# First projection stage computed by quarters of k, with the norm weight folded into the split, and a new order of all stages

**Profiler page.** The page is one execution under the profiler, slowest core; times in us unless marked ns, Lnnn a source line. Parts: engine busy times, 40 slices in busy tenths (PEclk is TensorE's granted clock), DMA queues, the critical chain, the costliest instruction groups (busy, mean ns, idle before and its releaser), DMA issues.

```text
span 377.4 us, 6792 instructions; the slowest of 8 cores (370.6 to 377.4 us)
## 1 busy us (share of the span) xinstructions
PE 354.4 (94%) x2478; PEld 333.0 (88%) x2478; DVE 242.1 (64%) x645; ACT 219.4 (58%) x438; POOL 157.2 (42%) x127
## 2 busy tenths in 40 slices
PE   6699999999999999999999999999999999949992
PEld 5599988999999999999889999999988898839881
DVE  3898759645366555433726773554886987855865
ACT  3569882654485356323337464454676769947953
POOL 0004544500574536420055023654617259736990
PEclk9699999999999999999999999999999999996997
DMA  7999820606522265105413460427697689990301
GB/s 200 317 330 331 224 75 5 220 4 150 156 89 81 23 133 155 30 0 164 117 57 111 121 125 10 133 43 199 172 243 174 183 221 259 257 332 23 125 17 56
DMA packets 19985, 53.42 MB, mean 142 GB/s; under 512 B 5472, under 2 KB 7520, under 8 KB 19952
## 3 DMA queue, kind: packets, MB, share of 16 engines
q1 hardware_dynamic: 19808, 52.96, 50.8%
q10 hardware_dynamic: 144, 0.03, 0.0%
HBM read 51.64 MB, written 0.56 MB: 138 GB/s over the span
## 4 chain that ended last, share of the span: by engine, by line
PE 81%; DMA 9%; DVE 4%; ACT 3%; issue 1%; SPq 1%; DVEq 0%; ACTq 0%
PE J L721 58%; PE PV L1108 6%; PE T L1015 6%; PE S L1084 5%; DMA WRRAW<-in_w_out 3%; DMA WRAW<-in_w_in 3%; DMA WVFRAW<-in_w_first 3%; PE S L721 2%; PE T L721 2%; DVE L L1160 1%; PE PV L1122 1%; PE PV L1379 1%; PE PV L721 1%; DVE KX L858 1%; ACT W L627 1%
## 5 line engine op out<-in xcount | busy, mean ns | idle before, releaser
L632 POOL TENSOR_TENSOR W<-WRAW,W 128x1024 fp32r<-128x1024 f32 x45 | 108.1, 2419 | 139.7 <-ACT W L627 139.3
L721 PE MATMUL J<-W,hT 128*128 128x256 f32 x792 | 104.8, 289 | 0.9 <-DVE W L632 0.8
L721 PE MATMUL J<-hT,W 128*128 128x512 f32 (+2 forms) x576 | 101.1, 331 | 0.0
L721 PEld LDWEIGHTS J<-W,hT 128*128 128x128 f32 x792 | 99.5, 195 | 1.5 <-DVE W L632 1.0
L721 PEld LDWEIGHTS J<-hT,W 128*128 128x128 f32 x576 | 88.3, 189 | 7.2
L627 ACT ACTIVATE W<-WRAW 128x1024 fp32r<-128x1024 f32 x48 | 49.4, 1054 | 4.9 <-DMA WRAW<-in_w_in 4.8
L1020 ACT ACTIVATE PT<-T 128x512 fp32r<-128x512 f32 (+2 forms) x56 | 24.6, 486 | 25.3 <-PE T L1015 21.3
L1128 ACT ACTIVATE L<-L,negm 128x640 f32<-128x640 f32 (+2 forms) x24 | 23.3, 970 | 22.5 <-DVE negm L1160 22.5
L808 ACT ACTIVATE KX<-J 64x512 fp32r<-64x512 f32 (+1 forms) x32 | 16.8, 526 | 28.1 <-DVE J L735 27.9
L1024 DVE TENSOR_TENSOR PT<-T,PT 128x512 fp32r<-128x512 f32 (+2 forms) x56 | 28.6, 546 | 2.6 <-ACT PT L1020 2.4
L632 POOL TENSOR_TENSOR WR<-WRRAW,WR 128x1024 fp32r<-128x1024 f32 x11 | 26.1, 2397 | 8.0 <-ACT WR L627 8.0
(11 more groups left out here) (192 smaller groups left out, 549.8 us busy)
## 6 DMA issues: line engine op xcount, KB each, us to landing
WRAW<-in_w_in SPq DMA_DIRECT2D x48, 512.0 KB, 6.6
WRRAW<-in_w_out SPq DMA_DIRECT2D x16, 512.0 KB, 7.2
xt<-in_xt SPq DMA_DIRECT2D x8, 512.0 KB, 12.0
XN<-in_x_rows SPq DMA_DIRECT2D x8, 512.0 KB, 12.0
BIAS_B<-cum_forget SPq DMA_DIRECT2D x8, 512.0 KB, 6.7
HK<-in_ext_bias SPq DMA_DIRECT2D x8, 192.0 KB, 4.1
WVFRAW<-in_w_first SPq DMA_DIRECT2D x4, 264.0 KB, 10.2
X<-in_x_rows SPq DMA_DIRECT2D x2, 512.0 KB, 6.7
```

The costliest lines, as they stand in the source:

```text
L632: eng.tensor_tensor(parts[LO], raw, parts[HI].bitcast(F32), ALU.subtract)\
L721: mm = nc.tensor.matmul(bank_of(gr)[:, 0:width(gr)], lhsT, rhs, start=(m == 0), stop=(m == per - 1))
```

**Starting point.**

| What | Before |
|---|---|
| Median time of three runs | 384.12 us |
| Span of the profiled execution, slowest core (core 1) | 377.4 us |
| Spans of the eight cores | 370.6 to 377.4 us |
| TensorE matmul busy (PE) | 354.4 us, 94% |
| VectorE (DVE) / ScalarE (ACT) / GpSimd (POOL) busy | 242.1 / 219.4 / 157.2 us |
| Share of TensorE on the chain that ended last | 81% |
| Moved by DMA | 53.42 MB, mean 142 GB/s |
| DMA rate in 0 to 10 us / 10 to 20 us / 20 to 30 us / 30 to 38.5 us | 199 / 326 / 334 / 323 GB/s |

**Computes.**

```python
def rms_norm(x, g):
    y = xf * lax.rsqrt(jnp.mean(xf * xf, axis=-1, keepdims=True) + NORM_EPS)
    return (y * g.astype(jnp.float32)).astype(x.dtype)

def layer_ab(x, norm_g, w_in, rel_bias, f_bias, w_out):
    h = rms_norm(x, norm_g)
    proj = h @ w_in
    qa, ka, va, qb, kb, vb, f_logit, gate = split_cols(proj, ...)
    log_f = jax.nn.log_sigmoid((f_logit + f_bias).astype(jnp.float32))
    ya = chunked_relbias_attention(...)
    yb = forgetting_attention(...)
    y = jnp.concatenate([ya.reshape(b, s, W_A), yb.reshape(b, s, W_B)], axis=-1)
    y = y * jax.nn.silu(gate)
    return x + y @ w_out
# layer C: the same frame with rotary sliding-window attention, then a final rms_norm
```

**Change tried.** The first stage goes by quarters of k. The eight tiles are taken as four pairs (duos), and a transfer brings one quarter of k of one pair (256 frames, 256 KB), 16 in all, mixed with the four weight quarters. TensorE does the first quarter (6 matmuls) of all eight groups, then the second, and so on. The weighing pass is gone: ScalarE writes HI as Copy with the scale g for each slice of k, and VectorE writes LO as x times g minus HI in one scalar_tensor_tensor for each slice of k. The row tiles XN come after x, the first of them between its last transfers. The semaphore of a first weight quarter is now one for each quarter, and GpSimd could split one (no word lets it). The word lists of all engines are in a new order through the whole kernel; the last output group is also another one.

```diff
+DUOS, QUARTERS = NT // 2, 4
+WEIGHED = ()
...
+def parts_of(what, n):
+
+    return QUARTERS if (what, n) == ("V", 0) else 2
...
-idle V.0.6:a V.0.6:b V.0.7:a V.0.7:b V.0.0:a V.0.0:b V.0.1:a V.0.1:b V.0.2:a V.0.2:b V.0.3:a V.0.3:b V.0.4:a V.0.4:b
...
+idle V.0.6:a V.0.7:a V.0.0:a V.0.2:a V.0.1:a V.0.5:a V.0.4:a V.0.3:a V.0.6:b V.0.7:b V.0.0:b V.0.2:b V.0.1:b V.0.5:b
+V.0.4:b V.0.3:b V.0.6:c V.0.7:c V.0.0:c V.0.2:c V.0.1:c V.0.5:c V.0.4:c V.0.3:c V.0.6:d V.0.7:d V.0.0:d V.0.2:d
+V.0.1:d V.0.5:d V.0.4:d V.0.3:d Q.0.0:a Q.0.0:b Q.0.1:a roots.0 Q.0.1:b roots.1 roots.2 K.0.0:a K.0.0:b K.0.1:a
+K.0.1:b cumulate K.0.3:a K.0.3:b K.0.2:a K.0.2:b G.0.0:a G.0.0:b scores.0.0 V.1.4:a V.1.4:b G.0.1:a G.0.1:b V.1.5:a
...
-first.hi.0 first.split.0 first.split.1 first.split.2 first.split.3 first.hi.1 first.hi.2 first.hi.3 first.square.0
-first.square.1 first.root.0 first.hi.4 first.hi.5 first.root.1 first.hi.6 first.square.2 first.hi.7 first.square.3
...
+first.hi.0.0 first.hi.1.0 first.split.0 first.hi.2.0 first.hi.3.0 first.split.1 first.hi.0.1 first.hi.1.1
+first.split.2 first.hi.2.1 first.hi.3.1 first.hi.0.2 first.hi.1.2 first.hi.2.2 first.hi.3.2 first.split.3 first.hi.0.3
+first.hi.1.3 first.hi.2.3 first.hi.3.3 first.square.0 first.square.1 first.root.0 hi.1.0 V.0.6 first.root.1 hi.1.1
+first.square.2 V.0.7 first.square.3 first.root.2 first.square.4 first.square.5 V.0.0 first.square.6 first.root.3
+first.square.7 round.0 first.root.4 V.0.2 hi.2.0 V.0.1 roots.0 V.0.5 hi.2.1 V.0.4 round.1 V.0.3 Q.0.0 exps logs hi.3.0
+roots.1 hi.3.1 Q.0.1 hi.4.0 roots.2 K.0.0 K.0.1 hi.4.1 K.0.3 K.0.2 G.0.0 exp.0.0 V.1.4 G.0.1 probs.0.0 exp.0.1 V.1.5
...
-first.weigh.0 first.weigh.1 first.lo.0 first.split.0 first.weigh.2 first.split.1 first.split.2 first.split.3
-first.lo.1 first.weigh.3 first.lo.2 first.lo.3 first.weigh.4 first.stats.0 first.weigh.5 first.lo.4 first.lo.5 negate
...
+first.split.0 first.lo.0.0 first.lo.1.0 first.lo.2.0 first.lo.3.0 first.split.1 first.lo.0.1 first.lo.1.1 first.lo.2.1
+first.lo.3.1 first.lo.0.2 first.lo.1.2 first.split.2 first.lo.2.2 first.lo.3.2 first.split.3 first.lo.0.3 first.lo.1.3
...
-x.0 x.1 first.0 x.2 first.1 first.2 first.3 x.3 rows.0 rows.1 x.4 x.5 x.6 x.7 rows.2 rows.3 rows.4 load.1 rows.5
...
+x.0.0 x.1.0 first.0 x.2.0 x.3.0 first.1 x.0.1 x.1.1 x.2.1 first.2 x.3.1 x.0.2 x.1.2 x.2.2 first.3 x.3.2 x.0.3 x.1.3
+rows.0 x.2.3 x.3.3 rows.1 load.1 rows.2 rows.3 rows.4 rows.5 rows.6 rows.7 square load.2 load.3 pads load.4 sums
+bias.0.0 bias.0.1 halo.0 load.5 bias.0.3 load.6 bias.0.4 load.7 load.8 bias.1.0 bias.1.1 bias.1.2 load.9 bias.1.3
...
-        xt0 = [at(f"xt0_{t}", [P, NK, P], F32, r_k + 4096 * place) for t, place in enumerate((0, 1, 2, 3, 6, 7, 4, 5))]
+        XT = [at(f"XT{d}", [P, NK, 2 * P], F32, r_k + 8192 * place) for d, place in enumerate((2, 0, 1, 3))]
...
-        s_x = [sem(f"x_tile_loaded{i}") for i in range(NT)]
+        s_x = [[sem(f"x_tiles_loaded{d}_{q}") for q in range(QUARTERS)] for d in range(DUOS)]
...
-        def dve_first_split(q):
+        def first_lo(eng, q):
             source, raw, parts = first_quarter(q)
-            dve.wait_ge(s_first_hi, q + 1)
-            nc.vector.tensor_tensor(parts[LO], raw, parts[HI].bitcast(F32), ALU.subtract).then_inc(s_first_lo, 1)
+            eng.wait_ge(s_first_hi, q + 1)
+            eng.tensor_tensor(parts[LO], raw, parts[HI].bitcast(F32), ALU.subtract).then_inc(s_first_lo[q], 1)
...
-            per = len(gr.ks) * len(terms)
+            per, parts = len(gr.ks) * len(terms), parts_of(gr.what, gr.n)
             before = None
-            for m in range(per // 2 * part, per // 2 * (part + 1)):
+            for m in range(per // parts * part, per // parts * (part + 1)):
                 k, (a, b) = gr.ks[m // len(terms)], terms[m % len(terms)]
-                if m == 0 or k == 4 and m % len(terms) == 0:
+                if m == 0 or m % len(terms) == 0 and (k == 4 or gr.what == "V" and gr.n == 0 and k % 2 == 0):
...
-                        pe.wait_ge(s_first_lo, k // 2 + 1)
+                        pe.wait_ge(s_first_lo[k // 2], 1)
...
+        def unit_number(d, q):
+
+            return DUOS * q + d + 1
+
+        def unit(d, q):
+
+            first, ks = FIRST_TILES[2 * d], range(NK // QUARTERS * q, NK // QUARTERS * (q + 1))
+            return ks, XT[d], slice(P * first, P * first + 2 * P)
...
-        def act_first_hi(n):
-            t = FIRST_TILES[n]
-            for part, ks in enumerate(first_parts(n)):
-                act.wait_ge(s_xgd, sum(len(first_parts(m)) for m in range(n)) + part + 1)
-                nc.scalar.activation(hT0[:, HI, ks, P * t:P * t + P], xt0[t][:, ks, :], ACT.Copy).then_inc(s_hhi, 1)
+        def act_first_hi(d, q):
+            ks, rows, tokens = unit(d, q)
+            if (d, q) in WEIGHED:
+                act.wait_ge(s_xgd, weighed_before(d, q) + 1)
+                each = slice(ks.start, ks.stop)
+                ins = nc.scalar.activation(hT0[:, HI, each, tokens], rows[:, each, :], ACT.Copy)
+            else:
+                act.wait_ge(s_x[d][q], 16)
+                for k in ks:
+                    ins = nc.scalar.activation(hT0[:, HI, k, tokens], rows[:, k, :], ACT.Copy, scale=g0[:, k:k + 1])
+            ins.then_inc(s_hhi, 1)
...
-        def dve_weigh(n):
-            t = FIRST_TILES[n]
-            dve.wait_ge(s_x[t], 16)
-            for ks in first_parts(n):
-                part = xt0[t][:, ks, :]
-                nc.vector.tensor_tensor(part, part, g0_wide[:, ks, :], ALU.mult).then_inc(s_xgd, 1)
-
-        def dve_first_lo(n):
-            t = FIRST_TILES[n]
-            for part, ks in enumerate(first_parts(n)):
-                hi = hT0[:, HI, ks, P * t:P * t + P]
-                dve.wait_ge(s_hhi, hlo_number(n, part))
-                nc.vector.tensor_tensor(hT0[:, LO, ks, P * t:P * t + P], xt0[t][:, ks, :], hi.bitcast(F32),
-                                        ALU.subtract).then_inc(s_hlo, 1)
...
+        def dve_first_lo(d, q):
+            ks, rows, tokens = unit(d, q)
+            dve.wait_ge(s_hhi, unit_number(d, q))
+            if (d, q) in WEIGHED:
+                each = slice(ks.start, ks.stop)
+                ins = nc.vector.tensor_tensor(hT0[:, LO, each, tokens], rows[:, each, :],
+                                              hT0[:, HI, each, tokens].bitcast(F32), ALU.subtract)
+            else:
+                for k in ks:
+                    ins = nc.vector.scalar_tensor_tensor(hT0[:, LO, k, tokens], rows[:, k, :], g0[:, k:k + 1],
+                                                         hT0[:, HI, k, tokens].bitcast(F32), ALU.mult, ALU.subtract)
+            ins.then_inc(s_hlo, 1)
...
-                def load_x(n):
-                    t = FIRST_TILES[n]
-                    sp.dma_start(xt0[t][:], xt[t]).then_inc(s_x[t], 16)
+                def load_x(d, q):
+                    ks = slice(NK // QUARTERS * q, NK // QUARTERS * (q + 1))
+                    sp.dma_start(XT[d][:, ks, :], xt[FIRST_TILES[2 * d] // 2][:, ks, :]).then_inc(s_x[d][q], 16)
...
-        arrays = {"xt": _np.ascontiguousarray(turned.reshape(NT, P, NK, P).transpose(0, 3, 2, 1)),
+        arrays = {"xt": _np.ascontiguousarray(turned.reshape(DUOS, 2 * P, NK, P).transpose(0, 3, 2, 1)),
```

More of the change, by code:

```diff
@@ L184 @@
+O1.0.1.45:a O1.0.1.45:b y1.67 O1.1.1.45:a O1.1.1.45:b O1.1.1.67:a O1.1.1.67:b O1.0.1.67:a O1.0.1.67:b last
 """
 SCALAR_ORDER = """
-first.hi.0 first.split.0 first.split.1 first.split.2 first.split.3 first.hi.1 first.hi.2 first.hi.3 first.square.0
-first.square.1 first.root.0 first.hi.4 first.hi.5 first.root.1 first.hi.6 first.square.2 first.hi.7 first.square.3
-V.0.6 V.0.7 hi.1.0 first.root.2 first.square.4 hi.1.1 first.square.5 V.0.0 first.root.3 round.0 first.square.6
-first.square.7 first.root.4 hi.2.0 roots.0 V.0.1 V.0.2 V.0.3 V.0.4 hi.2.1 round.1 V.0.5 Q.0.0 exps logs Q.0.1 roots.1
@@ L192 @@
[L192 to L196, removed]
@@ L206 @@
+exp1.4 hi.31.0 hi.30.1 exp1.5 hi.31.1 probs1.4 y1.0123 G1.3.1 exp1.6 probs1.5 exp1.7 probs1.6 hi.32.0 probs1.7 hi.32.1
+y1.45 y1.67 last
 """
 VECTOR_ORDER = """
-first.weigh.0 first.weigh.1 first.lo.0 first.split.0 first.weigh.2 first.split.1 first.split.2 first.split.3
-first.lo.1 first.weigh.3 first.lo.2 first.lo.3 first.weigh.4 first.stats.0 first.weigh.5 first.lo.4 first.lo.5 negate
-first.weigh.6 first.weigh.7 first.lo.6 first.stats.1 halves first.lo.7 V.0.6 first.stats.2 V.0.7 V.0.0 first.stats.3
@@ L213 @@
[L213 to L222, removed]
@@ L233 @@
-probs1.6 O1.0.1.0123 probs1.7 added1.6 gated1.6 y1.45 added1.7 gated1.7 O1.1.1.0123 y1.67 O1.1.1.45 O1.0.1.45
-O1.0.1.67 O1.1.1.67 last
+first.split.0 first.lo.0.0 first.lo.1.0 first.lo.2.0 first.lo.3.0 first.split.1 first.lo.0.1 first.lo.1.1 first.lo.2.1
+first.lo.3.1 first.lo.0.2 first.lo.1.2 first.split.2 first.lo.2.2 first.lo.3.2 first.split.3 first.lo.0.3 first.lo.1.3
+first.lo.2.3 first.lo.3.3 first.stats.0 negate V.0.6 first.stats.1 V.0.7 first.stats.2 first.stats.3 V.0.0 V.0.2
```

(39 more changed lines are left out.)

131 lines of the change are left out of this document (62 added, 69 removed).

**Effect.** Run time went up by 2.2%.

The changed kernel takes 391.11 us (median of 4 runs, 389.79 to 392.62), against 382.69 us before (380.76 to 384.41). The ratio is 1.0223, with a 95% interval of 1.0170 to 1.0275. The cores' spans are 378.7 to 388.0 us, against 370.6 to 377.4 us. So the kernel is slower, clear of the noise; whether by more than 2% this first measurement leaves open. A second measurement of both, beside each other on another chip, gave 389.82 us against 375.89 us, a ratio of 1.0391 (1.0346 to 1.0435). In this document, executions with cores whose mean granted clock was under 0.93 are left out of the times, and such cores out of the medians of core spans.

The account below looks back on a forecast made before the run. TensorE was taken to bound the kernel where the change acts, except at the start. 3.0 + 2.0 + 2.0, or 7 us, won, less 3 lost before the first K group, left 4: 380 us, range 375.5 to 384.5 us.

Parts of the forecast that it names:

- all three terms: Whole kernel: 7 us won at the first stage's end, 3 lost before the first K group, nothing for later stages' order.
- nothing for the new order, 2 us either way: Later stages: their new order was put at no gain or loss, with 2 us either way.
- the first real matmul at about 8 us instead of 10.99: Start of first stage: first weight quarter comes behind 512 KB of x instead of 1 MB; 3.0 us won.
- No second wait and no slow clock: First stage: the 2.03 us second wait for split first weights and about 2.0 us lost to the clock both go.
- The roots and the K weights hold the first K group: Behind the first stage: they hold the K group to about 42 us (45.97 before), losing 3 of the 7 us.
- The weight that the prediction gave to the row tiles: Behind the first stage: row tiles now come last, their bytes can hardly come earlier; part of the 3 us given back.
- The strongest way to the other side: Whole kernel: new order, evictions behind late squares and later waits cost 8 us more, 388 us; slower by over 1% 0.09.
- The weighing pass is not what TensorE waits for: First stage: the weighing pass leaves VectorE, but TensorE does not then wait for VectorE; no gain was put on it.

**Why the prediction was wrong.**

The prediction was 380 us, 4 us faster: 7 us won at the end of the first stage, 3 of them lost again at the turn to the K weights, and nothing for the new order of the later stages. The kernel is 8.4 us slower in the first measurement, and in a second one on another chip 13.9 us slower (389.82 against 375.89 us). The stage meant is the first projection, which the change computes by quarters of k; the turn is what lies between it and the first group of K.

**The main cause is the new order of the words, not the first stage.** With the stage by quarters kept, the row tiles (the second layout of x, of which ScalarE takes the squares for the norm) loaded early and all other words back in the old order, the median of the cores' spans was 374.0 us against 371.6 us before on the same chip, a loss of 2.4 us. With the same early row tiles and the new order it was 382.0 us against 370.7 us on another chip, 11.3 us, as with the whole change (382.7 against 371.4 us). So the order is 8.9 of 11.3 us. By the time of the slowest core it is about as much, 389.82 us for the whole change against 379.95 us with the old order, two executions, on the same chip. The new order of the later stages by itself, with the old first stage, cost 4.6 us (380.26 against 375.70 us), and the new stage with the new order up to the first gate group 7.9 us (383.56 against 375.70 us).

**The sum of the prediction missed in all three terms.** In medians of the cores, the kernel was to be 4 us shorter and became 11.3 us longer, 15.3 us apart. Of these, 6.5 us are the stage, which won 0.5 us and not 7; about 4 us are the turn, where 7.1 us were lost and not 3; and the remaining 4.7 us are the later stages, for which nothing was put.

**The step "nothing for the new order, 2 us either way" failed.** With only the later stages in the new order the kernel took 4.6 us more. TensorE was idle for 20.1 us against 17.8 and busy for 354.4 us against 352.4, in many small pieces. One place is seen in the trace: a weight split that VectorE did in 1.32 us took 2.98 us, since it now came during a split of GpSimd's, and TensorE waited 2.46 us instead of 0.80. But a wait of 0 to 3.4 us for ScalarE close to it is gone in the same order, so this place does not explain the loss. Which words made it was not tried.

**The step "the first real matmul at about 8 us instead of 10.99" failed.** In the medians it stayed: 11.7 us in the changed kernel, 11.6 us before. The prediction reckoned with the transfer of the weight quarter alone. ScalarE now needs the norm weights for its first split and waited 4.35 us for them, until 6.59 us. In its order the second pair of x came next, for which it waited until 8.76 us, and only then the first weights, at 9.57 us, which had landed by then. VectorE wrote the low part of the first tile behind that of the weights, from 10.93 us. DMA moved 126 to 193 GB/s in the first 10 us on the eight cores, against 177 to 205 GB/s before. TensorE waited 3.3 us there on the slowest core, 2.7 to 5.2 us on all.

**"No second wait and no slow clock" was half right.** The second wait of 2.03 us was gone, but with that first wait, in which TensorE did nothing, the granted clock fell to its lower level (1.2 GHz) for 3.4 to 6.8 us on six of eight cores in both traces of the changed kernel, as it had on eight and seven of eight before. In sum the stage ended at 36.8 us against 37.3 us on one chip, 0.5 us won and not 7.

**"The roots and the K weights hold the first K group" was right in kind and mis-sized.** They hold it, but to 51.4 us and not to 42 us, against 44.8 us before. Three things stand in it. First, the squares of the row tiles come behind ScalarE's last split, which waits for the last quarter of x until 28.3 us. The row buffers come free late, so from 30 to 40 us DMA moved 222 to 272 GB/s on the eight cores, where all had 304 GB/s or more before. Second, the identity, which TensorE needs for the roots, is rounded behind the last square, and TensorE waited up to 4.1 us for it in the first trace and up to 5.0 us in the second. Third, and priced nowhere in the prediction, these waits let the granted clock fall to its lower level again, for 3.4 to 10.2 us (6.8 us in the median) on all eight cores of the second measurement, where before it did so on none at this place; by an estimate from these lengths, at most half of them, 3.4 us in the median, is lost. A root's TENSOR_SCALAR of 128x2, which took 2.28 us behind a split of GpSimd's on the slowest core of the first trace, is no part of the common cause: none took over 0.18 us in the second trace, and one took about 1.5 us on every core before the change.

**The weight that the prediction gave to the row tiles missed the forget gate.** Loading them early brought the first K group from 51.4 to 48.5 us and the kernel nothing clear of the noise (11.3 us over before by the cores' spans, with and without). The forget gate is the gate of the second attention, whose values VectorE prepares and TensorE transposes before they are added up along the frames. ScalarE's new order puts two weight splits (the writing of the high parts of the next weights) between the gate's logarithms and the eviction of the second Q group, and VectorE does the last step of the preparation behind that eviction. There this step falls into a split of GpSimd's: a TENSOR_TENSOR of 128x64, it took 2.4 us on every core in all five traces of kernels with the new order at this place, and 0.22 us on every core of the kernel before, of the one with only the later order new, and of the one by quarters in the old order. TensorE waited for it up to 2.9 us in the first trace of the changed kernel, up to 1.5 us in the second and 1.3 to 3.0 us with the row tiles early. In the old order it did not wait there.

**The strongest way to the other side was named rightly.** It was that the new order, with late evictions and later waits, costs 8 us more, ending at 388 us; it came to 391 us. All outcomes slower by over 1% together had a chance of 0.09. The profile of the kernel before gave a reason for more: TensorE was busy for 94% of the span, and most words behind the first stage were moved, so there was little idle time in which a word at a worse place could hide. That is an argument and not a measurement.

**"The weighing pass is not what TensorE waits for" was right.** It does not stand in the chain of waits of the kernel before. VectorE's busy time still rose by 1.8 us: its two passes over x went from 19.7 us to one of 13.4 us, but single instructions that now came behind GpSimd's took more than that back.

The first profile of the changed kernel had a granted clock of 0.81 for about 18 to 21 us of the stage on all cores, and for some us more later on six. The second, on another chip, had 1.00 there and the ratio was higher, 1.039, so the outcome does not need it; what it cost in the first measurement was not separated. Nearly all of the difference between the two ratios lies in the kernel before, 382.69 us on the one chip and 375.89 us on the other; why was not found.

What stays open is how the 8.9 us of order divide into single words, and what the last 2.4 us are due to. Pairs over all of k, with the small transfers and the old order, were no cure: 6.0 us over before.

**What to carry to other kernels.**

When all engines run through fixed lists and TensorE is busy for 94% of the time, treat a new order of the lists as a change with a cost of its own, and measure it alone: here it outweighed the stage that it came with. Look there at each small VectorE instruction on a chain that TensorE waits for, and at what GpSimd is doing when it comes up. A first stage that goes by slices of k finishes all its groups at its end, so what is needed right behind it (row norms, an identity, the next weights) is best loaded and worked off within it; here that alone moved the first K group by 3 us and the time by nothing, and it takes the order of the other words as well. Before counting on an earlier start, follow every input of the first matmul to where it lands, and every word that stands ahead of it in its engine's list, not only the one that was waited for.

**What the runs showed of the hardware.**

**VectorE can wait out a whole GpSimd instruction, and GpSimd one of VectorE's.** A TENSOR_SCALAR of 128x2 elements took 2.28 us beside a GpSimd TENSOR_TENSOR of 2.35 us that had started 0.10 us before it, and 0.17 us where GpSimd was idle. A TENSOR_TENSOR of 128x64 took 2.37 us when it came 0.05 us after the start of GpSimd's, and 0.22 us in the old order. One of 128x1024 took 2.98 us instead of 1.32, coming 0.45 us after GpSimd's. The other way round, a GpSimd TENSOR_TENSOR that began 0.2 us after VectorE's of 1.32 us took 3.37 us instead of 2.41. The Trainium skill, "SBUF — State Buffer", "Who interferes with whom", states this: an instruction of VectorE with two SBUF inputs, or in a mode that uses both ports, contends with one of GpSimd that reads SBUF, and whoever comes second blocks for all of the first. The traces agree. It makes the place of a small instruction in the order worth up to 2.2 us, which is easily missed in a table of sums.

**The granted clock has a third value.** It was 0.81 for 18 to 21 us in the first stage on all eight cores in one profile, while the six profiles after it had 1.00 from 21 to 36 us; 12 matmuls of 264 columns took 1.79 us at it, and 48 took 5.80 us (12 in 1.45) at 1.00. The Trainium skill, "TensorE: Matmul & The Clock Gate", "Seeing it yourself", tells of a peak-current limiter that takes a whole die to 13/16 of the clock once three of its cores run dense matmuls. The value agrees, as 13/16 is 0.8125; that it comes from such a limiter no run here can show. In the profile of the kernel with pairs, cores 2, 3, 6 and 7 had 0.81 for about 163 us, and cores 0, 1, 4 and 5 beside them on the same two dies did not, which does not agree with a whole die being taken down.
